# Later first scores, one more round before transposes, a later memory norm, later splits, and the pool groups in reverse

## The edit

It has six parts. The units of `moba`, `diff` and `stick` and the cross heads start one round later (`rest` 1). A moba pair leaves one more round between its division (`head_weigh`) and its transposes (`head_turn`). The memory norm of layer 0 records its last addition at once and then lets three rounds go by before its finish is recorded. `merge` waits until a buffer of `whole` is open and records its split one round after its product. At the start the squares of x are recorded behind the conversion of the first weights. The pool groups go 3, 2, 1, 0, with the weight tiles and the order of the output projection's chunks to match.

```diff
--- before.py
+++ after.py
@@ -316,7 +316,7 @@
         slabs_plan(ins["ev_out"], range(8), 1536, 3)
         ffn_plan("ffn2", 0)
         ffn_plan("ffn1", 1)
-        tiles_plan(ins["od_in"], [4, 0, 5, 1, 2, 3, 6, 7, 8, 9], D)
+        tiles_plan(ins["od_in"], [4, 0, 5, 1, 2, 3, 9, 8, 7, 6], D)
         tiles_plan(ins["od_out"], range(8), D)
         ffn_plan("ffn2", 1)
 
@@ -964,6 +964,9 @@
                         yield True
                 done += [("fed", counts["fed"]), ("square", counts["square"])]
                 if l == 0:
+                    mem_norm.add_last()
+                    for _ in range(3):
+                        yield True
                     later.append(lambda: finish(mem_norm, QB))
 
             for l in range(DEPTH):
@@ -990,11 +993,11 @@
                 angles[name] = st.angle, st.size, st.marks[-1]
 
             rope_angle("32", "angle_g")
-            for k in range(KC):
-                norm.square(h[:, k, C0:TOK], [x_loaded[k]])
             for _ in range(NPART - 2):
                 convert()
                 settle()
+            for k in range(KC):
+                norm.square(h[:, k, C0:TOK], [x_loaded[k]])
             later.append(lambda: finish(norm, QB))
 
             add("joint_gain", dst=joint_gain[:, 0:KC], a=cols[:, COLUMNS["final"]:COLUMNS["final"] + KC],
@@ -1125,13 +1129,16 @@
                 merged, order = [], []
 
                 def merge(t, mixed_marks=mixed_marks, r_gate=r_gate, merged=merged, order=order, other=other):
+                    while not whole.open():
+                        yield True
                     order.append(t)
+                    last = len(order) > 5
                     s, y, free = whole.take()
                     st = add("merge", y=y[:, 0:N], a=mix[:, t, :], b=gate[:, t, :],
                              ready=flat(list(mixed_marks[t]), r_gate[t], free), done=sig("merged"))
-                    split(y[:, 0:N], st.done, other, t, C0, N, s, urgent=len(order) > 5)
                     merged.append(st.done)
                     yield True
+                    split(y[:, 0:N], st.done, other, t, C0, N, s, urgent=last)
 
                 d0, s0 = MOBA_T, MOBA_T + DIFF_T
                 turn_to = lambda d, t, r, cs, sw: turned_tile(norm, d[:, t, :], r, cs, sw, C0, N)
@@ -1156,10 +1163,10 @@
                 if l == 0:
                     rope_angle("64", "angle_v")
 
-                moba = [[when(lambda t=t: len(r_mqk) >= 2 * t + 2 and r_mv, lambda t=t: moba_unit(t))] for t in range(MOBA_T)]
-                diff = [[when(lambda t=t: len(r_dqk) >= 2 * t + 2 and r_dv, diff_unit(hd)) for hd in (2 * t, 2 * t + 1)]
+                moba = [[when(lambda t=t: len(r_mqk) >= 2 * t + 2 and r_mv, lambda t=t: moba_unit(t), 1)] for t in range(MOBA_T)]
+                diff = [[when(lambda t=t: len(r_dqk) >= 2 * t + 2 and r_dv, diff_unit(hd), 1) for hd in (2 * t, 2 * t + 1)]
                         + [when(lambda t=t: len(mixed_marks[d0 + t]) == 2, diff_norm(t))] for t in range(DIFF_T)]
-                breaking = [[when(lambda t=t: len(r_sqk) >= 2 * t + 2 and r_sv, lambda t=t: stick_unit(t))] for t in range(SB_T)]
+                breaking = [[when(lambda t=t: len(r_sqk) >= 2 * t + 2 and r_sv, lambda t=t: stick_unit(t), 1)] for t in range(SB_T)]
                 units = (breaking[0] + breaking[1] + moba[0] + [feed_memory(l, mem_loaded, mem_fed)] + moba[1] + diff[0] + moba[2]
                          + diff[1] + breaking[2])
                 need = lambda t: [1, 3, 1][(t >= d0) + (t >= s0)]
@@ -1202,7 +1209,7 @@
                                   [tu.done, r_xv], x, hd)
                     probs_t.free[s] = [mx.mixed]
 
-                weave([when(lambda hd=hd: len(r_q) > hd, cross_unit(hd)) for hd in range(X_H)],
+                weave([when(lambda hd=hd: len(r_q) > hd, cross_unit(hd), 1) for hd in range(X_H)],
                       chain(queries, rows_on(mem_norm, xv, r_xv, 512, 0, QB, xm)), active=4, rate=2)
                 norm = Norm(C0, N)
                 together = (5, list(range(X_H)), 3)
@@ -1532,8 +1539,8 @@
                                      [r_c[j], r_ck], r_cv, ycs, j, [col("sinks", j), col("sinks", 4 + j)])
 
                 weave([when(lambda j=j: len(r_c) > j and r_ck, lambda j=j: window_unit(j), 1) for j in range(4)],
-                      chain(run_on(tiles, x, 2, (0, TOK)), run([pool_tile(g) for g in range(4)], x)), active=4, rate=1)
-                add_to_h(Joined(ycs, yds), KC, META, SEQ, 1.0, following, feeds, together=(2, [0, 1, 4, 5, 6, 2, 7, 3], 6))
+                      chain(run_on(tiles, x, 2, (0, TOK)), run([pool_tile(g) for g in (3, 2, 1, 0)], x)), active=4, rate=1)
+                add_to_h(Joined(ycs, yds), KC, META, SEQ, 1.0, following, feeds, together=(2, [0, 1, 7, 6, 2, 5, 4, 3], 6))
 
         for_mix0, for_ffn20, for_ffn11, for_mix1, for_ffn21 = (Norm(*c) for c in 4 * [(0, TOK)] + [(META, SEQ)])
         ffn(xa, joint, 0, TOK, for_mix0, ("mixg0", xa), "ffn10", [lambda k=k: final_norm(k) for k in range(KC)])
```

## What the kernel has to compute

```python
def hybrid_mixer(hn, ...):                      # block one, twice
    proj = hn @ w_in                            # 1024 -> q, k, v, gate of three attentions
    a_o = moba_attention(rope(mq), rope(mk), mv)        # 6 heads of 64; causal softmax for 256 tokens
    b_o = diff_attention(rope(dq), rope(dk), dv, lam)   # 4 heads: softmax1 - lam * softmax2, then a norm
    c_o = stick_breaking_attention(sq, sk, sv)          # 6 heads of 64
    merged = concat([a_o * silu(mg), b_o * silu(dg), c_o * silu(sg)])
    return merged @ w_out
# then h += memory_cross_attention(rms_norm(h), rms_norm(mem), ...)   4 heads of 128

def odd_mixer(h, w_in, ...):                    # block two, once
    cq, ck, cv, dx = split_cols(h @ w_in, ODD_SIZES)
    yc = swa_sinks(norm(cq), norm(ck), cv, sinks)       # 8 heads in 4 pairs
    yd = pool_mixer(dx, d_mix, d_scale)                 # windows of 2, 4, 8 and 16 tokens, 128 features each
    return concat([yc, yd]) @ w_out
```

## The kernel as it stood

| | before |
|---|---|
| time, median of 3 runs (lowest to highest) | 1578.97 us (1576.36 to 1583.58) |
| the profiled execution: its time, its span | 1577.31 us, 1575.5 us |
| granted TensorE clock over the span | 0.991 |
| PE (TensorE matmul) busy | 1508.4 us (96%), 11699 instructions |
| PEld (its weight loads, over PE) busy | 1444.5 us (92%) |
| DVE (VectorE) busy | 995.9 us (63%) |
| ACT (ScalarE) busy | 812.8 us (52%) |
| POOL (GpSimd) busy | 305.7 us (19%) |
| chain of waits that ended last | PE 67%, DVE 5%, ACT 3% of the span |

### Its profile

One profiled execution on the slowest core, in us unless ns is written; L12 is line 12 of the kernel. 1 busy time (PEld: TensorE's weight loads), 2 busy tenths in 40 slices (PEclk: granted clock), 3 DMA queues, 4 the chain that ended last, 5 costly groups with the idle time before them and its releaser, 6 DMA issues.

```text
span 1575.5 us, 29061 instructions
## 1 busy us (share of the span) xinstructions
PE 1508.4 (96%) x11699; PEld 1444.5 (92%) x11699; DVE 995.9 (63%) x1741; ACT 812.8 (52%) x1455; POOL 305.7 (19%) x299
## 2 busy tenths in 40 slices
PE   7889998989999999999999999999999999899999
PEld 6778978878989999988888999999999997799999
DVE  6866756776757655568555665555565556776653
ACT  6656645556555444436555554444544445564442
POOL 3633101423201211011222121200121100122200
PEclk9999999999999999999999999999999999999999
DMA  7423634333535555553332555555555553265554
GB/s 248 130 94 100 202 125 138 124 104 120 189 108 168 173 180 163 175 195 127 119 121 88 178 177 174 174 165 184 175 174 176 168 189 123 81 196 184 185 183 137
DMA packets 72645, 244.69 MB, mean 155 GB/s; under 512 B 8896, under 2 KB 12224, under 8 KB 72512
## 3 DMA queue, kind: packets, MB, share of 16 engines
q1 hardware_dynamic: 72512, 242.84, 47.6%
HBM read 241.76 MB, written 1.05 MB: 154 GB/s over the span
## 4 chain that ended last, share of the span: by engine, by line
PE 67%; DVE 5%; ACT 3%; issue 1%; POOL 0%; DVEq 0%; ACTq 0%
PE bank L1576 21%; PE bank L1577 21%; PE bank L1581 21%; DVE w_lo L1893 1%; ACT w_hi L1729 1%; PE bank L1645 1%; PE bank L1717 1%; ACT prob L1798 1%; DVE prob L1884 1%; PE bank L1634 0%; PE bank L1607 0%; PE bank L1603 0%; PE bank L1639 0%; PE bank L1709 0%; DVE prob L1976 0%
## 5 line engine op out<-in xcount | busy, mean ns | idle before, releaser
L1893 DVE TENSOR_TENSOR w_lo<-w_raw,w_hi 128x1024 fp32r<-128x1024 f32 (+2 forms) x463 | 584.4, 1271 | 64.0 <-ACT w_hi L1729 62.7
L1576 PE MATMUL bank<-xa_hi,w_hi 128*128 128x272 f32 (+1 forms) x2136 | 552.3, 292 | 9.8 <-ACT w_hi L1729 9.3
L1729 ACT ACTIVATE w_hi<-w_raw 128x1024 fp32r<-128x1024 f32 (+2 forms) x463 | 469.6, 1020 | 157.7 <-PE bank L1581 133.6
L1577 PE MATMUL bank<-xa_lo,w_hi 128*128 128x272 f32 (+1 forms) x2136 | 541.3, 287 | 0.0
L1576 PEld LDWEIGHTS bank<-xa_hi,w_hi 128*128 128x128 f32 x2136 | 403.9, 189 | 19.1 <-ACT w_hi L1729 9.5
L1577 PEld LDWEIGHTS bank<-xa_lo,w_hi 128*128 128x128 f32 x2136 | 404.6, 189 | 1.0
L1581 PE MATMUL bank<-xa_hi,w_lo 128*128 128x272 f32 (+1 forms) x2136 | 310.9, 286 | 0.0
L1581 PEld LDWEIGHTS bank<-xa_hi,w_lo 128*128 128x128 f32 x2136 | 282.4, 188 | 0.0
L2119 POOL TENSOR_TENSOR ffn_lo<-whole,ffn_hi 128x272 fp32r<-128x272 f32 (+1 forms) x84 | 102.4, 1220 | 444.1 <-ACT ffn_hi L1729 444.1
L1577 PE MATMUL bank<-ffn_lo,w_hi 128*128 128x272 f32 (+1 forms) x704 | 177.8, 286 | 0.0
L1576 PE MATMUL bank<-ffn_hi,w_hi 128*128 128x272 f32 (+1 forms) x704 | 177.8, 286 | 0.0
(11 more groups left out here) (325 smaller groups left out, 1858.7 us busy)
## 6 DMA issues: line engine op xcount, KB each, us to landing
w_raw<-in_ffn_in SPq DMA_DIRECT2D x176, 512.0 KB, 3.6
w_raw<-in_ffn_out SPq DMA_DIRECT2D x64, 512.0 KB, 3.6
w_raw<-in_w_in SPq DMA_DIRECT2D x48, 512.0 KB, 3.6
w_raw<-in_ev_in SPq DMA_DIRECT2D x41, 512.0 KB, 3.5
w_raw<-in_ffn_out SPq DMA_DIRECT2D x32, 384.0 KB, 4.0
w_raw<-in_w_out SPq DMA_DIRECT2D x16, 512.0 KB, 4.1
w_raw<-in_od_in SPq DMA_DIRECT2D x10, 512.0 KB, 4.1
w_raw<-in_w_xk SPq DMA_DIRECT2D x8, 512.0 KB, 3.5
```

The lines of the kernel that those rows point to most:

```text
L1576: eng.matmul(st.o, st.wh[:, c], a_hi, start=st.first and j == 0, stop=False)
L1577: eng.matmul(st.o, st.wh[:, c], a_lo, start=False, stop=False)
L1729: return eng.activation(o, i, ACT.Copy)
L1893: eng.tensor_tensor(st.dst, st.src, st.hi.bitcast(F32), ALU.subtract).then_inc(S["lo"], 1)
```

## Expected

The prediction took TensorE as the limit, with only its idle time to win, at most 25.8 us. Terms of 8 + 1.5 + 2 + 1 = 12.5 us, less about a quarter, left 9 us: 1570 us, range 1562 to 1578 us.

## On the chip

The kernel now needs 1.7% less time.

The changed kernel takes 1552.85 us (median of 4, 1551.25 to 1554.54) against 1578.96 us for the kernel before in the same comparison: a ratio of 0.9832 with a 95% interval of 0.9806 to 0.9857.

The account below looks back on a forecast made before the run.

Parts of the forecast that it names:

- the cross heads' later start moves no end: Cross attentions: the heads' transposes must wait for the value rows anyway, so starting them later was given no gain.
- the 2.5 us of `moba_q`: Block one: scores wait 2.5 us for a released `moba_q`, counted within the 13.5 us of score waits.
- The later starts: Block one: one more 2.8 us weight tile ahead of the scores removes most of 13.5 us of waits, 7 to 9 us.
- The moba pairs' added round: Block one: transposes wait 6.2 us for divided probabilities; only moba pairs get the round, so 1 to 2 us won.
- The memory norm: The norm's sum waits 2.9 us once for GpSimd's addition; three rounds hide that, counted as 2 us.
- the later splits and the moved squares: Splits of `merge` and squares of x at the start: both counted as nothing.
- The odd mixer: Pool's product waits 3.2 us; with the one-step group last, three sums of about 0.45 us leave its final chain, 1 us.
- only idle time can be won: Where the change acts, TensorE is the limit but has gaps, busy 16.63 of 20 us; only these can be won.
- a ceiling of 25.8 us: Most that could be won, as the sum of TensorE's waits: 13.5 + 6.2 + 2.9 + 3.2 us.
- A quarter of the gain: About a quarter of the expected 12.5 us goes back to VectorE, busy 15.20 of 20 us there, leaving 9 us.

## Looking back

### Why the prediction was wrong

I had forecast 1570 us, 9 us won; the kernel took 1552.85 us, 26.1 us won. The direction was right, and the size by a factor of nearly three too small.

**The main cause: scores that no longer stall TensorE.** Starting every attention unit of block one, cross heads included, a round later, and nothing else, took the kernel from 1578.6 to 1560.9 us, 17.7 of the 26 us. In the old order the scores were recorded right behind the matmuls whose results they need, with the eviction and the rope sum between, and PE takes its steps in order, so whatever stood behind them waited too. One weight tile of 2.8 us put ahead of them covers waits of at most 2.6 us. In the trace before, the scores of `moba_k`, `diff_k` and `moba_q` waited 13.5 us up to 370 us; after, 0.3 us. Of the 26.0 us by which the span is shorter, 20.4 us were idle time of TensorE, and 19.8 of them lay in the mixers and cross attentions of block one. The clock has no part in what the two mixers won: together they hold 13.6 us at half clock before and after.

**The step that failed: "the cross heads' later start moves no end".** The prediction put this term at nothing, because the heads' transposes must wait for the value rows anyway. They do, but PE has work up to there and stands still only for the scores: it is PE's own line that sets when the value rows are done, and the scores stand in it ahead of them. In the trace of before, PE and its waits at the scores of the first cross attention were these (the cross heads keep their q in the buffers of `moba_q` and `moba_k`):

```profile
200.25 1.13 PE L1634 MATMUL bank<-cross_k,moba_q 128*128 128x256 f32 x4 [1.69 <-DVE moba_q L1926]
201.71 1.13 PE L1634 MATMUL bank<-cross_k,moba_q 128*128 128x256 f32 x4 [0.34 <-DVE moba_q L1926]
206.21 1.13 PE L1634 MATMUL bank<-cross_k,moba_q 128*128 128x256 f32 x4 [0.52 <-DVE moba_q L1926]
210.70 1.13 PE L1634 MATMUL bank<-cross_k,moba_k 128*128 128x256 f32 x4 [0.52 <-DVE moba_k L1926]
```

and after, none:

```profile
193.47 1.89 PE L1641 MATMUL bank<-cross_k,moba_q 128*128 128x256 f32 x8
198.04 1.02 PE L1641 MATMUL bank<-cross_k,moba_q 128*128 128x256 f32 x4
201.66 1.02 PE L1641 MATMUL bank<-cross_k,moba_k 128*128 128x256 f32 x4
```

The first cross attention as a whole (length, PE, PEld, DVE, ACT, POOL busy, granted clock, DMA share, GB/s), before and then after:

```profile
194.90:234.00 39.10, 35.95 (x224) 31.75 (x223) 21.17 (x40) 18.23 (x38) 0.74 (x1) 1.00 0.41 133
187.20:222.40 35.20, 34.86 (x223) 31.73 (x223) 20.96 (x40) 17.79 (x38) 0.74 (x1) 1.00 0.45 147
```

Each cross attention became 3.9 us shorter, 7.8 us in all; with the cross heads alone started at once again, both were 39 us again and the kernel took 1561.8 us. Of the 3.9 us, 2.8 are idle time and 1.1 busy time of the same matmuls, at full clock in both; why these took longer in the old order wasn't tried. The prediction had even counted the 2.5 us of `moba_q` among the mixers' waits, as waits for a released tile; they are the cross heads' scores waiting for their q to be evicted by VectorE. And the prediction's waits were read only up to 370 us, while the second cross attention, with another 3.1 us of them, lies behind that.

**The later starts were sized at about 8 us, and in the mixers alone they won 9.7 us** (2.8 and 6.9). That the two are close is partly luck, since 2.5 of the 13.5 us behind the estimate were the cross heads'. Within the whole change they are worth far more: with the mixers' units started at once again, and all the rest as changed, the kernel took 1575.0 us, 22.1 us more. In that kernel the waits for the rope sums were 16.0 us, where the kernel before had 11.0, and in the layer 1 mixer alone the clock was at 1.2 GHz for 20.4 us, where the changed kernel had 6.8. The parts are no terms of a sum.

**The moba pairs' added round was counted as 1 to 2 us won, and most likely it costs time.** It does take the waits for divided probabilities away (1.0 us with it, 10.3 us without), but with it stand two stalls of 4.8 and 4.9 us for the turned ones, with 6.8 us at half clock at each; without it the longest wait for a turned one is 0.8 us. Without the round the kernel took 1548.9 us, 3.9 us less than with it, though the intervals of the two ratios just overlap.

**The memory norm was counted as 2 us.** With norm, squares and splits put back the kernel took 1560.2 us, and the first mixer was 7.6 us longer: the wait for the norm's sum was 4.8 us, where it had been 2.9 in the kernel before, and of the 7.6 us, 4.7 are idle and 2.9 busy time, with 6.8 us more at half clock. That the later splits and the moved squares bring nothing held (0.5 us in the second mixer, which has no memory norm; and up to 60 us, behind the squares, the changed kernel had done 327 matmuls, the one with all three put back 333).

**The odd mixer was counted as 1 us, for a shorter last chain of sums; it won 3.7 us, most of it by the clock.** The prediction held that only idle time can be won, with a ceiling of 25.8 us, and its sum had no term for the clock at all; the kernel won 26.1 us. In the trace before, TensorE waits 2.50 us for the last pool group, and its clock is down behind it. The line with that wait, and the windows of the odd mixer and of the stretch behind the wait, before:

```profile
1356.96 0.96 PE L1723 MATMUL bank<-od_pooled,od_mix 128*128 128x256 f32 x2 [2.50 <-DVE od_pooled L1888]
```
```profile
1298.90:1367.30 68.40, 61.43 (x427) 50.56 (x427) 45.88 (x131) 35.56 (x92) 5.55 (x5) 0.93 0.32 106
1357.20:1364.00 6.80, 6.80 (x31) 4.74 (x31) 3.22 (x5) 1.75 (x3) 0.72 (x1) 0.50 0.24 77
```

The second window is 1.2 GHz throughout, with TensorE busy all the time, up to the first tile of the output projection. This stage had 10.2 us at half clock before and 3.4 us after: (10.2 - 3.4) / 2 = 3.4 us of the 3.7 as an estimate. As measured, TensorE's busy time fell by 3.0 us (61.43 to 58.44) and its idle time by 0.7: the wait for the pool fell from 3.2 to 0.3 us, but the waits for probabilities in this stage grew from 2.5 to 4.9 us. With the pool's old order alone put back both returned, 68.4 us and 10.2 us at half clock. The Trainium skill (TensorE: Matmul & The Clock Gate, Part 1: The HAM clock gate) says that the throttled rate is the array's default and that activity releases it, and its table has two states, 1.2 and 2.4 GHz. The traces agree: every record of the clock in them is at 1.00 or 0.50, in the changed kernel the three periods at half clock stand at waits (two begin inside the stalls of 4.8 and 4.9 us, one behind a wait of 1.4 us), and in the trace before, weight matmuls of the output projection that follow each other every 0.12 us from 1365 us on do so every 0.21 us ahead of 1363 us.

**A quarter of the gain, 3.5 us, was to be given back to VectorE; the give-back came at another engine.** In the changed kernel TensorE's waits for VectorE's probabilities up to 470 us fell from 7.2 to 1.0 us, while those for ScalarE's copies of the turned ones grew from 1.9 to 10.5 us. With the later starts alone the former grew, from 7.2 to 10.8 us, and the latter to 5.6.

Over the whole kernel the time at half clock fell from 27.3 to 17.1 us, at half speed an estimated 5.1 of the 26.1 us. 1.5 us of the gain lies in the feed-forwards and the even mixer, which the change doesn't touch. A period of 3.4 us at 1.2 GHz stood there, between 844 and 869 us, in the traces of three of the kernels (837.4 us for the stretch) and not in five (835.9 to 836.0 us). TensorE's wait ahead of it, 2.24 us for a sum of squares, is the same in all eight, so what makes the clock fall in some of them is open, and the 1.5 us aren't credited to any part of the change.

### What to carry to other kernels

On TensorE, busy here for 96% and fed in recorded order, every wait on its own line is lost time, whether or not the waiting piece has slack itself: put independent work of the length of the longest wait between a piece and what it needs, and read these waits over all stages in which the pattern occurs. Price a wait on TensorE with what stands behind it too: in a cross attention 3.1 us of short waits cost 3.9 us, and behind a wait of 2.5 us in the odd mixer 6.8 us at half clock cost some 3 us more. Try the parts of such a change singly: the kernel was 3.9 us faster without one of the six here, and the later starts in the mixers were worth 10 us alone and 22 us with the others.

### What the runs showed of the hardware

The same 427 matmuls of the odd mixer took 57.00 us of busy time with no half clock in the stage and 61.43 us with 10.2 us of it, and the stage's length went from 64.2 to 68.4 us. The 224 matmuls of a cross attention were busy for 35.95 us with four waits at their scores and for 34.86 us without them, at a granted clock of 1.00 in both.

A wait of 2.5 us for the last pool group stood in three traces, and a period of 6.8 us at 1.2 GHz at or close behind it in all three. A wait of 2.24 us in the even mixer stood in all eight traces, and a period of 3.4 us at 1.2 GHz behind it in only three.

Two kernels with nearly the same sum of waits for `prob` and `prob_t` (11.5 us with two stalls near 5 us, 12.6 us with none over 1.1 us) differed by 3.9 us in their medians, the one with the smaller sum being the slower. Its granted clock was 0.993 to 0.994 in four executions, that of the other 0.994 to 0.998; the intervals of their ratios to the kernel before just overlap.
